# Every second slab of the down projection loaded through GpSimd's queue

**Profiler page.** How to read it: one execution, slowest core, us unless ns; L and a number is a source line. 1 busy time by engine, 2 the same in 40 slices (tenths; PEclk the granted TensorE clock), 3 DMA queues, 4 the chain that set the end, 5 groups by cost and what they waited for, 6 DMA issues and landing times.

```text
span 842.7 us, 7959 instructions; the slowest of 8 cores (819.4 to 842.7 us)
## 1 busy us (share of the span) xinstructions
PE 706.2 (84%) x2822; PEld 425.3 (50%) x2822; DVE 653.9 (78%) x523; ACT 575.5 (68%) x512; POOL 190.3 (23%) x182
## 2 busy tenths in 40 slices
PE   3999889899999989988976798777886777987695
PEld 2766566656576658554433444433443433543342
DVE  4878968857577789998875787777887777987776
ACT  5657678857567788877766678556577556866664
POOL 0201850150100112000004422344422344011010
PEclk9888778877878877887879979889889889899998
DMA  8998999999878999999999999999999999999994
GB/s 253 341 346 254 325 300 327 333 340 308 285 256 268 299 343 322 317 343 342 343 327 343 341 338 329 344 339 344 332 332 341 325 337 331 323 340 340 346 318 123
DMA packets 40953, 268.41 MB, mean 318 GB/s; under 512 B 5921, under 2 KB 6347, under 8 KB 9383
## 3 DMA queue, kind: packets, MB, share of 16 engines
q1 hardware_dynamic: 38922, 265.01, 94.2%
q0 software_dynamic: 896, 2.36, 1.1%
q10 hardware_dynamic: 1096, 0.53, 0.2%
HBM read 267.23 MB, written 0.65 MB: 318 GB/s over the span
## 4 chain that ended last, share of the span: by engine, by line
PE 34%; DVE 20%; DMA 19%; POOL 13%; ACT 7%; issue 6%; ACTq 0%; SPq 0%; DVEq 0%; POOLq 0%
PE ps L1123 32%; DMA raw<-in_slabs 19%; DVE w_lo L782 16%; POOL aext L471 8%; ACT w_hi L501 6%; POOL conv L484 2%; POOL conv_term L482 1%; PE ps L1311 1%; DVE sum L821 1%; POOL conv L487 1%; DVE aext L821 1%; POOL conv L480 1%; POOL aext L472 0%; PE ps L1388 0%; DVE hid L782 0%
## 5 line engine op out<-in xcount | busy, mean ns | idle before, releaser
L782 DVE TENSOR_TENSOR w_lo<-raw,w_hi 128x2048 fp32r<-128x2048 f32 (+1 forms) x258 | 566.5, 2220 | 141.7 <-ACT w_hi L501 140.8
L501 ACT ACTIVATE w_hi<-raw 128x2048 fp32r<-128x2048 f32 (+1 forms) x259 | 469.4, 1842 | 80.8 <-DMA raw<-in_slabs 61.1
L1123 PE MATMUL ps<-w_hi,h_stack 128*84 128x512 f32 x352 | 110.6, 442 | 52.4 <-ACT w_hi L501 47.0
L471 POOL TENSOR_SCALAR aext<-aext,cst 128x8 f32<-128x8 f32 x11 | 66.7, 6062 | 271.3 <-DVE aext L821 271.3
L1123 PE MATMUL ps<-w_lo,h_stack 128*84 128x512 f32 x352 | 110.1, 438 | 15.5 <-DVE w_lo L782 13.0
L1123 PEld LDWEIGHTS ps<-w_hi,h_stack 128*84 128x84 f32 x352 | 57.3, 172 | 85.4 <-issue 61.0
L1123 PEld LDWEIGHTS ps<-w_lo,h_stack 128*84 128x84 f32 x352 | 52.3, 166 | 69.7 <-DVE w_lo L782 51.2
L1123 PE MATMUL ps<-w_hi,h_own 128*84 128x512 f32 (+1 forms) x256 | 83.7, 456 | 0.0
L1123 PE MATMUL ps<-w_lo,h_own 128*84 128x512 f32 (+1 forms) x256 | 80.2, 442 | 2.5 <-DVE w_lo L782 2.4
L1123 PE MATMUL ps<-w_hi,hid_stack 128*84 128x512 f32 (+1 forms) x220 | 60.1, 404 | 6.0 <-ACT w_hi L501 6.0
L1123 PE MATMUL ps<-w_lo,hid_stack 128*84 128x512 f32 (+1 forms) x176 | 50.8, 411 | 16.2 <-DVE w_lo L782 15.2
(11 more groups left out here) (241 smaller groups left out, 738.3 us busy)
## 6 DMA issues: line engine op xcount, KB each, us to landing
raw<-in_slabs SPq DMA_DIRECT2D x246, 1024.0 KB, 12.3
raw<-in_slabs SPq DMA_DIRECT2D x12, 256.0 KB, 17.3
xT<-in_x_all SPq DMA_DIRECT2D x4, 528.0 KB, 12.1
raw<-in_slabs SPq DMA_DIRECT2D x1, 512.0 KB, 9.7
cst<-in_consts SPq DMA_DIRECT2D x1, 418.0 KB, 14.6
x<-in_x_tok SPq DMA_DIRECT2D x1, 336.0 KB
out_y<-x SPq DMA_DIRECT2D x1, 168.0 KB
out_y<-x ACTq DMA_DIRECT2D x1, 168.0 KB
```

What stands on the lines that cost most here:

```text
L471: own.add(nc.gpsimd.tensor_scalar(halo, halo, const("flag", 1), None, ALU.mult))
L501: return nc.scalar.activation(out, in_, ACT.Copy, scale=scale)
L782: return nc.vector.tensor_tensor(out, a, b, op)
L1123: return nc.tensor.matmul(out, lhs, rhs, start=start, stop=stop, skip_group_check=True)
```

**Starting point.**

| what | value |
| --- | --- |
| time, median of 3 runs | 841.2 us (840.11 to 844.96) |
| profiled execution | 844.58 us, span 842.7 us (core 6) |
| busy, PE / DVE / ACT / POOL | 84% / 78% / 68% / 23% |
| DMA over the span | 268.41 MB, 318 GB/s |
| SyncE's queue (q1), share of 16 DMA engines | 94.2% |
| software queue (q0), share of 16 DMA engines | 1.1% (2.36 MB) |
| chain that ended last, largest parts | PE 34%, DVE 20%, DMA 19%, POOL 13% |

**Reference program.**

```python
def conv_ffn(h, buf, w_up, conv_w, conv_b, w_down):
    T = h.shape[1]
    z = h @ w_up
    a, v = z[..., :D_FF], z[..., D_FF:]          # D_FF = 5632
    ext = jnp.concatenate([buf.astype(a.dtype), a], axis=1)
    conv = conv_b
    for k in range(CONV_W):                      # CONV_W = 3
        conv = conv + conv_w[k] * ext[:, k:k + T]
    hid = jax.nn.silu(conv) * v
    return hid @ w_down, ext[:, -(CONV_W - 1):]
...
x = x + f
...
y = rmsnorm(x, norm_final_g)                     # D_MODEL = 2048
```

**Change tried.** Of the slabs of the down projection, every second one from 207 to 245 (20 slabs) is issued by GpSimd after its last convolution step, under the same condition on `slab_used`, and counted in semaphores of its own; SyncE passes over them. The products with the last norm's weight stand between those issues: the first two behind the issues of slabs 229 and 239, the other two behind the last issue.

```diff
+BY_POOL = list(range(AT["down", 0] + 1, FINE, 2))
...
+        pool_full = [sem(f"pool_full{s}") for s in range(RING)]
...
             for g in range(NSLAB):
+                if g in BY_POOL:
+                    continue
                 for i in range(4):
...
-            for n in range(4):
+            def gain(n):
                 at = slice(n * CHUNK, (n + 1) * CHUNK)
                 pool.wait_ge(ysq_done, n + 1)
                 pool.wait_ge(gain_done, n + 1)
                 nc.gpsimd.tensor_tensor(x1[:, at], x1[:, at], g_fin[:, at], ALU.mult).then_inc(y_gain, 1)
 
+            for g in BY_POOL:
+                pool.wait_ge(slab_used, g - RING + 1)
+                pool.dma_start(raw[slot_of(g)][:, :], slabs[g, :, :]).then_inc(pool_full[slot_of(g)], 16)
+                for n in range(4):
+                    if g - 12 in (END["down", n], END["down", n] + 1):
+                        gain(n)
+            for n in range(2, 4):
+                gain(n)
+
...
             def split_hi(g):
                 s = slot_of(g)
-                if g < FINE:
-                    act.wait_ge(raw_full[s], 16 * (g // RING + 1))
+                if g in BY_POOL:
+                    act.wait_ge(pool_full[s], 16 * sum(at % RING == s for at in BY_POOL if at <= g))
+                elif g < FINE:
+                    act.wait_ge(raw_full[s], 16 * sum(at % RING == s and at not in BY_POOL for at in range(g + 1)))
                 if g >= HI_RING:
```

**Forecast.** The prediction took the loads to bound the down projection. A load gap of about 4 us makes ScalarE 8 us late, some of it made up: plus 2 to 8, most likely plus 5, so 846 us, range 838 to 855.

**Effect.** New time over old: 1.0116, so slower.

The changed kernel takes 851.54 us (median of 4 runs, 851.08 to 852.11), the kernel before 840.88 us beside it: ratio of the means 1.0116, 95% interval 1.0074 to 1.0157. By the medians it is 10.7 us slower, by the interval 6.2 to 13.2 us: clear of the noise, though under 2%.

The account below looks back on a forecast made before the run.

Parts of the forecast that it names:

- In the down projection the loads bound the kernel: Down projection, 760 to 780 us: DMA engines fully busy at 344 GB/s, about 3.05 us for a slab of 1 MB.
- GpSimd comes to its first slab only after the last convolution: Start of GpSimd's list: it reaches slab 207 only once the last convolution has ended, at 712.2 us.
- ScalarE's split of slab 208 comes about 8 us late: After the last convolution: ScalarE's split of 208 begins near 720.7 us instead of 712.5, since 207 lands near 718.5.
- The loads stop for about 4 us, from 711.6 to 715.5 us: Around the last convolution: SyncE's slabs end near 711.6 us, GpSimd's data flow near 715.5, a gap of about 4 us.
- SyncE's slab 214 waits until 207 is used: SyncE's queue before the gap: 214 is held until 207 is used, leaving only 208, 210 and 212 behind 206.
- Some of the delay is made up from 720 to 740 us: At 720 to 740 us loads already fall short, 313 against 344 GB/s, 1.8 us lost, so some delay is recovered.
- the sum: Whole kernel: the change adds 2 to 8 us, most likely 5.
- An issue by GpSimd takes 0.95 to 5.0 us: GpSimd's slab issues: each costs 0.95 to 5.0 us, as its issues among the page gathers did.
- the slower way: Down projection: GpSimd's issues drag on beside VectorE, for 855 us; no chance of its own, slower overall 0.52.
- Two queues keep the engines fuller: The 110 us behind the gap: 5% returns 5.5 us; more, with a shorter gap, about 836 us; faster overall 0.13.
- The range, 838 to 855 us: Whole kernel: forecast span around 846 us, with chances faster 0.13, same 0.35, slower 0.52.

**Why the prediction had the right direction and too small a loss.**

The main cause of the 10.7 us: GpSimd takes its slabs in program order behind its last convolution, so slabs 207, 209, 211 and 213, the first four of its twenty, are issued too late. Before the change SyncE had sent them from 684.2 to 705.1 us on a core whose convolution ended at 712.2 us, 28 to 7 us before that end; now all four go out right behind it. The loads run at 210 GB/s instead of full while every second slab is missing, and ScalarE stands until 207 is there. With these four slabs issued by SyncE as late as that, and no load of the stream through GpSimd, the kernel was 9.2 us slower (7.1 to 9.5) than the kernel before, run beside it; with the same four through GpSimd, and no others, 9.6 us (7.8 to 10.8). With those four left in time and the other 16 through GpSimd it was 2.5 us slower (1.2 to 3.0).

Point by point:

- **"In the down projection the loads bound the kernel": right.** The DMA engines' share from 740 to 820 us is 0.98 to 1.01 in both kernels. From 680 to 720 us the cores load at 262.5 GB/s at the median, against 333.5 before; the bytes missing are worth 8.5 us of loading, and the kernel ends 10.7 us later.
- **"GpSimd comes to its first slab only after the last convolution": right.** The first issue came 0.4 us after the start of the convolution's last instruction (706.98 and 706.58 us).
- **ScalarE's split of slab 208 comes about 8 us late: right, in part by luck.** Its split began 0.75 us after the start of the convolution's last instruction before, and 10.15 us after it now (716.73 - 706.58): 9.4 us later. Two errors in the way there nearly cancelled: the working put some 3.3 us on GpSimd's issue of slab 207 and 3.05 us on its transfer, while the issue took 0.63 us and the slab landed 7.1 us after the issue began.
- **The loads stop for about 4 us, from 711.6 to 715.5 us: this is the step that failed.** The term was sized at half of what was measured, and it lay elsewhere: not a stop behind SyncE's last slabs, but loads at 210 to 236 GB/s from 690 to 710 us on the profiled core, beginning 17 us before GpSimd's first issue, and 8.5 us worth in all. The estimate took 17.4 us from issue to landing, the median from 700 to 843 us, where the ring is full of slabs in flight. So it had slab 206 land at 702.4 us and 211 at 717.7, and three more of SyncE's slabs behind 206 keep the engines busy to 711.6. In the kernel before, 206 was issued at 682.0 us and landed 12.7 us later, near 694.8; 211 was issued at 700.3 and landed 10.2 us later, near 710.5. From 690 to 707 us a landing took 7.0 to 11.3 us there, 9.7 at the median: ScalarE had just stood 6.4 us for a convolution, the ring was mostly landed, and few slabs were queued. So no queue was there to live on. Once SyncE passed over every second slab, its loads went out every 4.6 us instead of every 2.3 and landed after 4.8 us. The engines were half idle from 690 us on (share 0.51). A slab of 1.05 MB every 4.6 us is 228 GB/s, near the 210 that the windows show. The Trainium skill, "DMA: Bandwidth & Descriptors", section "Anatomy of one DMA — SWDGE (gpsimd) path", puts a transfer through GpSimd at a fixed 2.0 us plus its bytes at 436 GB/s, an estimate of 4.4 us for a slab. The 4.8 us of this trace are near it, but they are of SyncE's queue; the first slab through GpSimd took 7.1 us, with a slab of SyncE's issued 2.6 us ahead of it and three more of its own right behind.
- **SyncE's slab 214 waits until 207 is used: wrong by one.** It waits for 206, and went out at 704.3 us, ahead of GpSimd's first. That one more slab did not fill the loads: from 705 to 710 us they ran at 236 GB/s.
- **Some of the delay is made up from 720 to 740 us: wrong.** From 720 to 740 us the loads ran at 323 GB/s on the profiled core, no better than other cores of the kernel before had (313 to 340). VectorE is busy for 19.87 of these 20 us (19.91 on the slowest core before), so slots come free no faster. The 10.7 us at the end are no less than the delay of ScalarE (9.4 us) or the shortage of the loads (8.5 us); the sum, most likely plus 5, had taken 3 us off its own 8 us for ScalarE.
- **An issue by GpSimd takes 0.95 to 5.0 us: too high.** That was the cost of gathers; a plain slab took 0.54 us at the median. So the issues did not drag on beside VectorE, and the slower way that was named for that, 855 us, did not happen.
- **Two queues keep the engines fuller: not seen.** From 740 to 820 us the profiled core loaded at 340 GB/s, against 343 from 740 to 815 us on the slowest core before; the engines were already full.
- **The range, 838 to 855 us: that it holds 851.5 is partly luck.** The sum itself ended at plus 8 us, 849; the part of the range above that stood for issues that drag on, which did not happen.

What stays open: the 2.5 us that remain with the other 16 slabs in GpSimd's queue. The loads around the last convolution were full there (325 to 338 GB/s), so it is not the same shortage. In the chain that ended last on the profiled core of that run, three loads issued by GpSimd went out 0.28 to 0.40 us after their slot came free, where SyncE's take 0.02 us in the kernel before: about 0.9 us along that chain, as an estimate; no run isolates it. Added to the 9.2 us of the late slabs, the 2.5 us make 11.7, within the interval of the measured loss (6.2 to 13.2 us, from the ratio's 1.0074 to 1.0157). What the single slabs of the four cost was not measured one by one: with 207 and 209 issued ahead of the convolution and 211 and 213 behind it, ScalarE's wait was back at 6.43 us, but the kernel was still 5.6 us slower (4.9 to 6.3).

**What to carry to other kernels.**

Before a load moves to another engine, find where that engine stands in its own program when the load would have been issued: a load that comes behind a wait loses its lead, here 28 to 7 us. And the queue that keeps the other slabs does not fill the hole: in this ring of 8 slots SyncE, passing over every second slab, sent one every 4.6 us instead of every 2.3. Read the depth of the queue (issue to landing) from the very stretch, not from the median of a longer one; right after a stall it was little more than half of it here (9.7 against 17.4 us). In this stage, bound by loads, the shortage ahead of it was not made up later.

**What the runs showed of the hardware that was not expected.**

- With a slab of 1 MB issued every 4.6 us and landing 4.8 us later, so about one under way at a time, the loads ran at 210 GB/s, with the DMA engines' share at 0.51 to 0.57 (690 to 700 us). With several queued (a landing took 18.3 us at the median) they ran at 333 to 351 GB/s in the windows of 20 us from 740 to 820 us.
- GpSimd's plain issues took 0.54 us each at the median while VectorE was busy for 14 to 20 of every 20 us (720 to 820 us); its gathers earlier in the kernel take 0.95 to 5.0 us.
- The granted clock of TensorE fell to 0.50 (1.2 GHz) after it had run nothing from 705 us on, stood there from 710 to 720 us although it worked again for 3.26 us of the last 5, and was back at 1.00 (2.4 GHz) from 725 us.
